# Opening of a two-layer decoder step: samples and their young state rows in one product, tile by tile, with the squares on ScalarE

## The diff under test

State rows 8 to 14 of each sample (56 rows) are loaded under the 64 sample rows of `xrow`, and the samples are scaled by row norm and gain before the products, so one product of 120 rows replaces the two. The older eight rows are used by the widest window alone, in a product of the last group. The sample columns no longer pass through `d_s`; ScalarE and VectorE read them from PSUM. Gain and state rows are loaded in other pieces and at other places of the queue. In the first group, TensorE runs prompt tile 0, then for each tile of the width prompt tile 1 and the samples. The 32 last prompt rows get their gain on GpSimd. ScalarE squares `hT`, and GpSimd only adds.

```diff
-WARM = (10, 4, 5)
+WARM = (10, 5, 10)
...
-            idr = sb("idr", [P, BP], F32, r)
-            srow = sb("srow", [P, D], F32, r)
+            idr = sb("idr", [P, BS], F32, r)
+            far = sb("far", [P, NC], F32, r)
             gain = sb("gain", [P, D], F32, r)
-            junk = gain
+            junk = sb("junk", [P, D], F32, r)
+            pad3 = sb("pad3", [P, 304], F32, r)
             xrow = sb("xrow", [P, TT, D], F32, r)
-            d_s = sb("d_s", [P, MT, NS], F32, r)
         with ExitStack() as r:
...
-            state = A["state_pool"][0].rearrange("b r d -> (b r) d")
             parts = (slice(0, NC), slice(NC, D))
+            near = slice(NS, NS + NSEQ * NEAR)
 
             def pool_load(n):
                 sp.dma_start(w_raw[:, n % RING], w_pool[n // 2, n % 2]).then_inc(w_in[n % RING], 16)
+
+            def near_load(i):
+                sp.dma_start(xrow[near, 2, parts[i]], A["state_near"][:, parts[i]]).then_inc(state_in[i], 16)
+
+            def gain_load(i, rows, at):
+                sp.dma_start(gain[rows, at], A["mix_rows"][rows, at]).then_inc(gain_in[i], 16)
+
+            def residual_load(g):
+                sp.dma_start(hT[:, MT * g:MT * g + MT, :], A["x_cols"][:, MT * g:MT * g + MT, :]).then_inc(h_in[g], 16)
 
             for t in range(TT):
                 src = A["x_prompt"][0, t * P:(t + 1) * P, :] if t < 2 else A["x_sample"].rearrange("b t d -> (b t) d")
                 sp.dma_start(xrow[0:ROWS[t], t, :], src).then_inc(x_in[t], 16)
-            sp.dma_start(srow[0:NSEQ * PAD, parts[0]], state[:, parts[0]]).then_inc(state_in[0], 16)
+            gain_load(0, slice(0, NS), parts[0])
+            near_load(0)
             sp.dma_start(vecs[:, :], A["vec_cols"]).then_inc(vecs_in, 16)
             pool_load(0)
+            gain_load(1, slice(0, NS), parts[1])
+            near_load(1)
             pool_load(1)
-            sp.dma_start(srow[0:NSEQ * PAD, parts[1]], state[:, parts[1]]).then_inc(state_in[1], 16)
             pool_load(2)
+            residual_load(0)
             pool_load(3)
-            for g in range(GROUPS):
-                sp.dma_start(hT[:, MT * g:MT * g + MT, :], A["x_cols"][:, MT * g:MT * g + MT, :]).then_inc(h_in[g], 16)
-            sp.wait_ge(x_sq, TT)
-            sp.dma_start(gain[:, :], A["norm_mix"][0:1, :].broadcast_to([P, D])).then_inc(gain_in, 16)
+            sp.dma_start(far[0:NS, :], A["state_far"]).then_inc(state_in[2], 16)
+            for g in range(1, GROUPS):
+                residual_load(g)
+            gain_load(2, slice(P - GP, P), slice(0, D))
...
-                for at, n in ((B0, P + 16), (B1, P), (BS, NS)):
-                    select(band[:, g, at:at + n], [[1, n]], -1)
+                for rows, at, n in ((slice(0, P), B0, P + 16), (slice(0, P), B1, P), (slice(0, NS), BS, NS)):
+                    select(band[rows, g, at:at + n], [[1, n]], -1)
                     if w < TS or n > NS:
-                        select(band[:, g, at:at + n], [[-1, n]], 1, base=w - 1)
-                same = band[:, g, BS:BS + NS].rearrange("p (b t) -> p b t", t=TS)
+                        select(band[rows, g, at:at + n], [[-1, n]], 1, base=w - 1)
+                same = band[0:NS, g, BS:BP].rearrange("p (b t) -> p b t", t=TS)
                 select(same, [[-TS, NSEQ], [0, TS]], 1)
-                past = band[:, g, BP:BP + NS].rearrange("p (b t) -> p b t", t=TS)
-                select(past, [[-PAD, NSEQ], [-1, TS]], 1, base=w - 16)
-                pool.affine_select(out=past, in_=past, compare_op=ALU.is_ge, fill=0.0, base=PAD - 1,
-                                   pattern=[[PAD, NSEQ], [0, TS]], channel_multiplier=-1).then_inc(band_drawn, 1)
+                if w > TS:
+                    past = band[0:NS, g, BP:BP + NS].rearrange("p (b t) -> p b t", t=TS)
+                    select(past, [[-TS, NSEQ], [-1, TS]], 1)
+                    select(past, [[TS, NSEQ], [0, TS]], -1, base=TS - 1)
+                near = band[NS:P, g, BS:BP].rearrange("p (b t) -> p b t", t=TS)
+                select(near, [[-NEAR, NSEQ], [-1, TS]], 1, base=w - TS)
+                if w > TS:
+                    select(near, [[-NEAR, NSEQ], [0, TS]], 1)
+                pool.affine_select(out=near, in_=near, compare_op=ALU.is_ge, fill=0.0, base=NEAR - 1,
+                                   pattern=[[NEAR, NSEQ], [0, TS]], channel_multiplier=-1).then_inc(band_drawn, 1)
+                pool.wait_ge(band_drawn, g + 1)
...
-            squares(0, 0)
-            pool.wait_ge(u_ok, 2)
+            link(pool.memset(acc[:, :], 0.0))
+            for k in range(KT):
+                pool.wait_ge(sq_ok, k + 1)
+                pool.tensor_tensor(acc[:, :], acc[:, :], sqt[:, :], ALU.add).then_inc(ssq_ok, 1)
+                pool.wait_ge(ssq_ok, k + 1)
+            x = xrow[P - GP:P, 1, :]
+            pool.wait_ge(d_ok, KT)
+            link(pool.tensor_scalar(x, x, rcol[P - GP:P, 1:2], None, ALU.mult))
+            pool.wait_ge(gain_in[2], 16)
+            pool.tensor_tensor(x, x, gain[P - GP:P, :], ALU.mult).then_inc(tail_ok, 1)
+            pool.wait_ge(tail_ok, 1)
+            pool.wait_ge(u_ok, GROUPS)
             pool.dma_start(O["pool_prompt"][0, 0], xrow[P - PAD:P, 1, :]).then_inc(pool_out, 16)
             pool.dma_start(O["pool_new"], xrow[0:NS, 2, :]).then_inc(pool_out, 16)
...
-            for t in range(TT):
+
+            def square(t):
+
                 act.wait_ge(x_in[t], 16)
                 if t:
                     act.wait_ge(x_sq, t)
                 act.activation(junk[0:ROWS[t], :], xrow[0:ROWS[t], t, :], ACT.Square,
                                accum_out=xcol[0:ROWS[t], t:t + 1]).then_inc(x_sq, 1)
+
+            def tile_root(t):
+
                 act.wait_ge(r0_inv, 2 * t + 2)
                 r = rcol[0:ROWS[t], t:t + 1]
                 act.activation(r, r, ACT.Sqrt).then_inc(r0_ok, 1)
+
+            square(0)
+            tile_root(0)
+            square(1)
+            square(2)
+            tile_root(1)
+            tile_root(2)
             act.wait_ge(vecs_in, 16)
             split_pool(0)
...
-                    act.wait_ge(ds_ok, k + 1)
+                    act.wait_ge(d_ok, k + 1)
                     act.activation(a_hi[:, k, 0:TP], X[i][:, 0:TP], ACT.Copy, scale=vec(V_MIX + k))
-                    act.activation(a_hi[:, k, TP:T], d_s[:, i, :], ACT.Copy).then_inc(d_hi_ok, 1)
+                    act.activation(a_hi[:, k, TP:T], X[i][:, TP:T], ACT.Copy).then_inc(d_hi_ok, 1)
...
@@ -865,6 +907,9 @@
                 for k in range(MT * g, MT * g + MT):
                     act.wait_ge(evicted, k + 1)
                     op_split(0, k, vec(V_FFN + k))
+                    if k:
+                        act.wait_ge(ssq_ok, k)
+                    act.activation(sqt[:, :], hT[:, k, :], ACT.Square).then_inc(sq_ok, 1)
 
...
             def band_of(g, t):
 
                 at = slice((B0, B1, BS)[t], (B1, BS, BP)[t])
-                rows, r = slice(0, ROWS[t]), rcol[0:ROWS[t], t:t + 1]
+                if t == 2:
+                    own = band[0:NS, g, at]
+                    v.tensor_tensor(own, own, ident[0:NS, 0:NS], ALU.subtract).then_inc(band_ok, 1)
+                    return
+                r = rcol[:, t:t + 1]
                 if g == 0:
-                    n = (B0, B1, BS)[t]
-                    link(v.tensor_scalar(idr[rows, n:n + ROWS[t]], ident[rows, 0:ROWS[t]], r, None, ALU.mult))
-                v.scalar_tensor_tensor(out=band[rows, g, at], in0=band[rows, g, at], scalar=r, in1=idr[rows, at],
+                    n = (B0, B1)[t]
+                    link(v.tensor_scalar(idr[:, n:n + P], ident[:, :], r, None, ALU.mult))
+                v.scalar_tensor_tensor(out=band[:, g, at], in0=band[:, g, at], scalar=r, in1=idr[:, at],
                                        op0=ALU.mult, op1=ALU.subtract).then_inc(band_ok, 1)
+
+            def samples(g):
+
+                x = xrow[0:NS, 2, g * NC:(g + 1) * NC]
+                v.wait_ge(gain_in[1 if g else 0], 16)
+                v.scalar_tensor_tensor(out=x, in0=x, scalar=rcol[0:NS, 2:3], in1=gain[0:NS, g * NC:(g + 1) * NC],
+                                       op0=ALU.mult, op1=ALU.mult).then_inc(u_ok, 1)
 
             def bands(g):
 
                 v.wait_ge(band_drawn, g + 1)
                 for t in range(TT):
                     band_of(g, t)
+                samples(g)
 
             def d_lo(g):
-
-                def samples(i):
-                    k = MT * g + i
-                    v.wait_ge(d_ok, k + 1)
-                    link(v.tensor_copy(d_s[:, i, :], X[i][:, T:T + NS]))
-                    v.scalar_tensor_tensor(out=d_s[:, i, :], in0=X[i][:, TP:T], scalar=vec(V_MIX + k), in1=d_s[:, i, :],
-                                           op0=ALU.mult, op1=ALU.add).then_inc(ds_ok, 1)
-
-                def low(i):
+                for i in range(MT):
                     k = MT * g + i
                     v.wait_ge(d_hi_ok, k + 1)
```

(103 more changed lines are left out.)

## The program it belongs to

```python
POOL_WINDOWS = (2, 4, 8, 16)

def rmsnorm(x, g):
    xf = x.astype(jnp.float32)
    y = xf * lax.rsqrt(jnp.mean(xf * xf, axis=-1, keepdims=True) + EPS)
    return (y * g.astype(jnp.float32)).astype(x.dtype)

def pool_mixer(u, buf, pos0, w_group, scale):
    u_ext = jnp.concatenate([buf.astype(u.dtype), u], axis=1).astype(jnp.float32)
    cs = jnp.cumsum(jnp.pad(u_ext, ((0, 0), (1, 0), (0, 0))), axis=1)
    ...
    for g, w in enumerate(POOL_WINDOWS):
        s = cs[:, P + 1:P + 1 + T, sl] - cs[:, P + 1 - w:P + 1 - w + T, sl]
        outs.append(s / cnt[None, :, None])
    pooled = jnp.concatenate(outs, axis=-1)
    d = (pooled - u_ext[:, P:]).reshape(B, T, N_POOL_GROUPS, POOL_GROUP_DIM)
    y = jnp.einsum('btgc,gcd->btgd', d, w_group.astype(jnp.float32)).reshape(B, T, D)
    y = y * scale.astype(jnp.float32)
    new_buf = u_ext[:, T:]
    ...
# in the layer: u = rmsnorm(h, norm_mix); h += mixer(u); h += mlp(rmsnorm(h, norm_ffn))
```

## Where the time went without the edit

| | |
|---|---|
| time, median of 3 (lowest to highest) | 2485.57 us (2483.57 to 2488.39) |
| the profiled execution: its own time, its span | 2484.14 us, 2482.4 us |
| granted clock of TensorE, mean | 0.995 |
| TensorE busy | 2459.7 us, 99% of the span |
| VectorE, ScalarE, GpSimd busy | 49%, 36%, 20% of the span |
| share of the chain that ended last | PE 94%, DVE 3%, DMA 1% |

### Its profile

The page is one execution under the profiler, slowest core; times in us unless marked ns, Lnnn a source line. Parts: engine busy times, 40 slices in busy tenths (PEclk is TensorE's granted clock), DMA queues, the critical chain, the costliest instruction groups (busy, mean ns, idle before and its releaser), DMA issues.

```text
span 2482.4 us, 43447 instructions
## 1 busy us (share of the span) xinstructions
PE 2459.7 (99%) x16356; PEld 2409.5 (97%) x16356; DVE 1211.6 (49%) x1422; ACT 898.9 (36%) x1059; POOL 493.9 (20%) x623
## 2 busy tenths in 40 slices
PE   9999999999999999999999999999999999999998
PEld 8999999999999999999888889999999999999997
DVE  6644444444444454444478885544444444434444
ACT  5333333333323333333355553333233233333332
POOL 6521022012101332210012123221022003101331
PEclk8999999999999999999999999999999999999999
DMA  6544444445445444455366664454454454445543
GB/s 226 158 148 148 152 146 150 148 148 151 148 148 152 145 151 136 145 142 154 104 228 225 226 212 158 147 152 147 149 152 145 151 150 146 152 148 148 152 145 114
DMA packets 197670, 387.88 MB, mean 156 GB/s; under 512 B 12135, under 2 KB 12135, under 8 KB 197063
## 3 DMA queue, kind: packets, MB, share of 16 engines
q1 hardware_dynamic: 197214, 386.11, 49.9%
q0 software_dynamic: 384, 0.78, 0.1%
HBM read 364.67 MB, written 22.64 MB: 156 GB/s over the span
## 4 chain that ended last, share of the span: by engine, by line
PE 94%; DVE 3%; DMA 1%; ACT 0%; issue 0%; SPq 0%; DVEq 0%; ACTq 0%
PE G L1558 29%; PE G L1560 29%; PE G L1559 29%; PE X L1818 1%; DMA srow<-in_state_pool 1%; DVE w_lo L1084 1%; PE X L1781 1%; PE X L1589 1%; PE X L1825 0%; DMA w_raw<-in_mlstm_w_out 0%; DVE cst L1475 0%; PE G L1859 0%; DVE op_lo L1176 0%; PE G L1863 0%; PE G L1861 0%
## 5 line engine op out<-in xcount | busy, mean ns | idle before, releaser
L1084 DVE TENSOR_TENSOR w_lo<-w_raw,w_hi 128x1024 fp32r<-128x1024 f32 x648 | 827.1, 1279 | 1171.0 <-ACT w_hi L791 1164.9
L791 ACT ACTIVATE w_hi<-w_raw 128x1024 fp32r<-128x1024 f32 x608 | 644.3, 1060 | 1311.8 <-PE G L1560 1281.7
L1558 PE MATMUL G<-op_hi,w_hi 128*128 128x320 f32 x2816 | 875.4, 311 | 3.6 <-DVE w_lo L1084 2.9
L1560 PE MATMUL G<-op_hi,w_lo 128*128 128x320 f32 x2816 | 869.7, 309 | 0.0
L1559 PE MATMUL G<-op_lo,w_hi 128*128 128x320 f32 x2816 | 869.7, 309 | 0.0
L1558 PE MATMUL G<-a_hi,w_hi 128*128 128x320 f32 x2304 | 711.7, 309 | 1.4 <-DVE a_lo L1380 1.2
L1559 PE MATMUL G<-a_lo,w_hi 128*128 128x320 f32 x2304 | 710.9, 309 | 0.0
L1560 PE MATMUL G<-a_hi,w_lo 128*128 128x320 f32 x2304 | 710.8, 309 | 0.0
L1558 PEld LDWEIGHTS G<-op_hi,w_hi 128*128 128x128 f32 x2816 | 529.2, 188 | 12.1 <-issue 6.1
L1559 PEld LDWEIGHTS G<-op_lo,w_hi 128*128 128x128 f32 x2816 | 529.4, 188 | 2.4 <-issue 1.0
L1560 PEld LDWEIGHTS G<-op_hi,w_lo 128*128 128x128 f32 x2816 | 529.2, 188 | 0.0
(11 more groups left out here) (280 smaller groups left out, 1023.2 us busy)
## 6 DMA issues: line engine op xcount, KB each, us to landing
w_raw<-in_ffn_w_up SPq DMA_DIRECT2D x256, 512.0 KB, 3.7
w_raw<-in_ffn_w_down SPq DMA_DIRECT2D x256, 512.0 KB, 3.7
w_raw<-in_mlstm_w_in SPq DMA_DIRECT2D x96, 512.0 KB, 3.8
w_raw<-in_mlstm_w_out SPq DMA_DIRECT2D x32, 512.0 KB, 4.5
cst<-in_state_mlstm_C SPq DMA_DIRECT2D x24, 512.0 KB, 3.7
out_C_sample<-cst SPq DMA_DIRECT2D x24, 512.0 KB, 3.2
w_raw<-in_pool_w SPq DMA_DIRECT2D x8, 512.0 KB, 11.7
w_raw<-in_state_mlstm_C SPq DMA_DIRECT2D x8, 512.0 KB, 3.9
```

Source lines behind the costliest of these rows:

```text
L791: act.activation(w_hi[:, c % RING], w_raw[:, c % RING], ACT.Copy).then_inc(w_hi_ok, 1)
L1084: v.tensor_tensor(w_lo[:, slot], w_raw[:, slot], w_hi[:, slot].bitcast(F32), ALU.subtract).then_inc(w_lo_ok, 1)
L1558: pe.matmul(G[:, m, 0:T], w_hi[:, slot, t, w], hi[:, k, :], start=first and t == 0, stop=False)
L1560: ins = pe.matmul(G[:, m, 0:T], w_lo[:, slot, t, w], hi[:, k, :], start=False, stop=last and t == CK - 1)
```

## A guess before measuring

TensorE was taken to set the end, busy without long gaps from about 28 us. The terms -1.5 + 4 + 1 - 1.2 were summed as +2 us on 2485.57 us, giving 2487.5 us, range 2480 to 2493 us.

## Measured

About level: a run takes 0.15% less time than it did.

The changed kernel takes 2482.09 us (median of 20, 2479.96 to 2484.94) against 2485.58 us (median of 20) for the kernel before: ratio 0.9985, 95% interval 0.9978 to 0.9991, so about 3.5 us less. The profiled execution of it has its own time of 2481.15 us and a span of 2479.4 us, 3.0 us less than the span before.

What follows compares the result with a forecast made beforehand.

Steps and rivals of the forecast that it cites:

- The opening: Start through the third group: later start, dropped state products, low clock as long as before; about 1.5 us given back.
- the dropped state product: Opening, three of four groups: 0.43 us each; about 2.5 us less in the second group, 1.4 us in the third.
- the later start: Opening, second group's products: gain and state load ahead of the second pool weight, so they start 1 to 2 us later.
- One for one: Whole kernel: TensorE busy without long gaps from about 28 us, so an opening's shift moves the end equally.
- The squares on ScalarE: Mixer's later part: squares wait for GpSimd's additions, four rounds take 6 us against 1.91; fourth group's products about 4 us late.
- the cheaper differences: VectorE's differences get cheaper, which was claimed to gain nothing more.
- The feed-forward's start: Before the feed-forward: the wait of 1.72 us grows by about 1 us.
- The gain products taken from VectorE: Feed-forward: VectorE loses 5.6 us of gain products, removing the wait of 1.21 us at 81.98 us.
- The way to the other side: Rival: samples' earlier products keep the clock up (some 5 us), squares hide, 2479 us; faster by over 0.2% given 0.20.

## Looking back

### Why the prediction was wrong

The change was forecast to cost 2 us, and it saved about 3.5 us (2485.58 to 2482.09 us). The main cause of the saving: in three of four groups the change does away with the products of 64 rows that stood between products of 120 and 128 rows. With that alone put into the kernel before (the samples' product stretched over 128 rows with zeros, nothing else changed) the fourth group's differences started 4.9 us earlier, against 4.4 us for the whole change; the time of that kernel fell from 2485.24 to 2483.74 us, which is not clear of noise. With the samples' product cut back to 64 rows in the changed kernel (it leaves the young state rows out of the sums) they started 0.9 us later than before the change, and the kernel took 2486.20 us, so the saving was gone. Why only 3.5 us remain: TensorE arrives early and then waits 2.72 us for an eviction, with its clock low afterwards.

Taken apart at four points of the traces, forecast against measured, in us relative to the kernel before (the norm's sum is the product that adds up the squares behind the mixer):

| part | forecast | measured |
|---|---|---|
| until the fourth group's differences start | -1.5 | -4.43 (44.37 - 48.80) |
| from there to the fourth group's weight products | +4 | +2.56 |
| from there to the feed-forward | +1 | +0.90 |
| from there to the norm's sum | -1.2 | -1.54 |
| rest of the span | 0 | -0.49 |

- **The opening, the step that failed.** The forecast priced the dropped state product at its own 0.43 us and kept the low clock as long as before. The product itself was only part of it. A tile of differences at full clock fell from 1.25 us to 0.68 us: the extra full-row product is worth 0.91 - 0.68 = 0.23 us (0.91 us is a tile with all products over full rows), the 64-row shape 1.25 - 0.91 = 0.34 us. And work at the lower clock lasted 5.9 us (21.84 to about 27.7 us) instead of 12.2 us (19.23 to 31.4 us). It lasted 4.2 and 5.3 us in two other traces of this opening, 7 us with the samples' product stretched in the kernel before, and 11 us with it cut back to 64 rows in the changed kernel. Piece by piece, the later start cost 2.6 us (forecast 1 to 2 us); the second group's differences took 3.7 us less (forecast 2.5 us), the weight products behind them 1.1 us less (forecast nothing), and the third group's differences 2.2 us less (forecast 1.4 us). The forecast's own terms add up to a saving of 1.9 to 2.9 us, of which it kept 1.5 us, since it held the clock low for as long as before. The later start came from behind the second weight, as the forecast had it: ScalarE's split of it came at 19.51 us instead of 15.52 us.

The first sign of it was in the trace of before: a gap of 0.22 us before each load of a 64*128 operand, and eight passes in 1.25 us a tile, 0.16 us each. Products of 120 and 128 rows alone took 0.11 us a pass in the other kernels. The Trainium skill (TensorEngine Tiling (Array Packing), section Key Properties) says that changing the tiling mode drains TensorE. The traces agree, if the 64*128 that the profile prints is such a mode: 0.34 us a tile at full clock for one 64-row product between full ones, and a tile of 1.24 us with two of them side by side against 1.20 us with one. In the fourth group the change leaves one such product in each tile, for the eight older rows; a tile takes 1.20 us there instead of 0.68 us.

- **One for one.** The forecast took TensorE to set the end, so that an earlier opening would move the end one for one. It did not: with the samples' product stretched in the kernel before, 4.9 us at the fourth group's differences became 2.2 us at the norm's sum, as TensorE waited 4.04 us for VectorE's eviction.

- **The squares on ScalarE.** The mechanism was right. The chain of square, addition and next square took 5.42 us (49.63 to 55.05 us) for four tiles, where 6 us were estimated and four op_hi had taken 1.91 us before. Before, the next weight split began 1.82 us after the first op_hi, so the chain delayed the splits by 3.6 us. Yet the fourth group's products came only 2.6 us later after the group's differences, and not 4 us, because the cheaper differences, which the forecast said gain nothing more, did gain: ScalarE began op_hi 5.26 us after the group's first differences' product instead of 6.31 us. With the squares back on GpSimd the wait fell from 2.72 us only to 1.77 us, so it is not the squares' alone. There VectorE was busy for 28.00 of the 28 us from 46 to 74 us, and the pair of weight splits ahead of the eviction took 3.03 us instead of 2.36 us.

The Trainium skill (GPSIMD Engine Reference, section Specifications) says that GpSimd shares its SBUF interfaces with VectorE, with contention for VectorE's instructions that have two SBUF inputs. The splits are such instructions, and the traces agree.

- **The feed-forward's start.** The size came out right by luck, as the cause was another. The wait of 1.72 us was to grow by 1 us; it went. In its place came the lower clock behind the wait of 2.72 us: the 48 passes of the fourth group's weight products took 9.9 us (59.10 to 69.00 us) instead of 7.1 us at full clock. When that wait was filled with unused products, the clock stayed at its upper level, but the unused products delayed the next ones, and the sum of squares came only some 0.5 us earlier, counted from the fourth group's differences.

- **The gain products taken from VectorE.** The wait of 1.21 us in the feed-forward went, as forecast. That the moved gain products alone took it away was not tried.

- **The way to the other side.** The forecast named a faster outcome, with the clock kept up by earlier products of the samples and the squares hidden. The direction came true and the mechanism did not: TensorE stood idle for 4.99 us ahead of the second group, the clock was at 0.50 behind it, and the squares were not hidden.

What stays open: between the sum of squares and the end, the changed kernel gained 0.5 us in its profiled execution, with no difference in the code there. It is within what the same stretch varies by (below). Whether the second weight, loaded ahead of gain and state rows, would give back the 2.6 us at the start was not tried, nor was the fourth group without its product of 64 rows.

### What to carry to other kernels

Among full-row products a small one with 64 rows can cost more than one with 120 or 128: compare the time of a tile and look for gaps in the weight loads where the row count changes, and stretch or pack the operand, or put such products side by side, before counting what a product itself takes. (Side by side was seen in one trace alone, 1.24 us a tile against 1.20 us.) When TensorE gets faster in one stage, ask which in-order chain it will wait for next, and whether that wait brings the clock down; here 4.4 us won in the opening became 2.5 us at the end of the mixer. Price a square moved between engines by the chain of its handovers and by what the other engine's accesses cost there, not by busy time.

### What the runs showed of the hardware that I had not expected

In the changed kernel a wait of 2.72 us ahead of the fourth group's products was followed by half clock for 6.1 us; with the squares back on GpSimd a wait of 1.77 us there was not followed by any. And the stretch from the norm's first sum to the third, whose code is the same in all these kernels, differs between executions, as the line of that product shows for the kernel before and for the changed kernel with the samples' product over 64 rows (first and last start; the latter is the slowest of its ten executions, 2491.39 us):

```profile
L1630 PE MATMUL X<-acc,one x6: 431/432/432, 89.1 to 1584.8; 128*128 128x320 f32 x6
```

```profile
L1681 PE MATMUL X<-acc,one x6: 431/432/432, 91.6 to 1592.0; 128*128 128x320 f32 x6
```

It is 1495.7 us in the one and 1500.4 us in the other, where the windows show the clock low for longer (a mean of 0.97 from 1350 to 1400 us and from 1450 to 1500 us, where the kernel before has 1.00). The opening varies too: in the three kernels whose code is the same up to there, the second group's differences started at 21.09, 21.29 and 21.84 us. So differences of 2 us in an opening are read from the trace, and only after that from the time of the whole kernel.
